# First attention of a two-part transformer kernel: the differential heads' start placed inside the memory product

**Trace summary.** One profiled execution on the slowest core, in us unless ns is written; L12 is line 12 of the kernel. 1 busy time (PEld: TensorE's weight loads), 2 busy tenths in 40 slices (PEclk: granted clock), 3 DMA queues, 4 the chain that ended last, 5 costly groups with the idle time before them and its releaser, 6 DMA issues.

```text
span 1517.1 us, 18745 instructions
## 1 busy us (share of the span) xinstructions
PE 1459.4 (96%) x7206; PEld 1199.5 (79%) x7206; DVE 1055.5 (70%) x1432; ACT 729.8 (48%) x1104; POOL 77.3 (5%) x133
## 2 busy tenths in 40 slices
PE   8998999999999999998899999999999989999998
PEld 7885777888887888888778888788888767788886
DVE  5797565886777777766487777877677678675544
ACT  6544544544355434364554334544345765554342
POOL 7200100000000000010000000000000000000000
PEclk9998999999999999999899999999999999899999
DMA  8861434687856978634368878587883610566560
GB/s 299 281 240 38 141 137 165 224 297 256 279 193 222 319 247 279 240 118 142 100 237 302 287 258 284 175 304 268 281 286 127 215 42 1 181 193 201 188 208 28
DMA packets 189087, 314.21 MB, mean 207 GB/s; under 512 B 6896, under 2 KB 100440, under 8 KB 189000
## 3 DMA queue, kind: packets, MB, share of 16 engines
q1 hardware_dynamic: 148800, 232.87, 46.2%
q10 hardware_dynamic: 38408, 75.65, 13.8%
q0 software_dynamic: 1792, 4.51, 0.9%
HBM read 311.92 MB, written 1.07 MB: 206 GB/s over the span
## 4 chain that ended last, share of the span: by engine, by line
PE 81%; DVE 8%; ACT 5%; POOL 3%; issue 2%; DMA 1%; POOLq 0%; ACTq 0%; DVEq 0%
PE ps L1167 24%; PE ps L1169 23%; PE ps L1168 23%; PE ps L1176 5%; PE ps L1496 2%; PE ps L1314 2%; PE ps L1442 1%; DVE wlo L1123 1%; DVE rmax L2331 1%; ACT whi L1104 1%; ACT sp L1860 1%; DVE tmp L2015 1%; POOL sp L2648 0%; DMA raw<-in_nsa_w_out 0%; DMA w2s<-in_nsa_cmp_w 0%
## 5 line engine op out<-in xcount | busy, mean ns | idle before, releaser
L1123 DVE TENSOR_TENSOR wlo<-raw,whi 128x2048 fp32r<-128x2048 f32 (+2 forms) x168 | 381.5, 2274 | 109.6 <-ACT whi L1104 109.3
L1167 PE MATMUL ps<-whi,aT 128*128 128x512 f32 (+3 forms) x1000 | 399.8, 400 | 7.0 <-DVE aTl L2003 4.0
L1169 PE MATMUL ps<-wlo,aT 128*128 128x512 f32 (+3 forms) x1000 | 388.4, 388 | 0.0
L1168 PE MATMUL ps<-whi,aTl 128*128 128x512 f32 (+3 forms) x1000 | 387.1, 387 | 0.0
L1104 ACT ACTIVATE whi<-raw 128x2048 fp32r<-128x2048 f32 (+2 forms) x166 | 314.1, 1896 | 35.5 <-PE ps L1169 28.0
L1167 PEld LDWEIGHTS ps<-whi,aT 128*128 128x128 f32 x1000 | 188.4, 188 | 50.4 <-issue 10.2
L1169 PEld LDWEIGHTS ps<-wlo,aT 128*128 128x128 f32 x1000 | 188.0, 188 | 39.6
L1168 PEld LDWEIGHTS ps<-whi,aTl 128*128 128x128 f32 x1000 | 188.7, 189 | 34.1
L1802 ACT ACTIVATE hT<-ps 128x256 fp32r<-128x256 f32 (+1 forms) x102 | 42.2, 413 | 342.3 <-PE ps L1176 342.3
L1167 PE MATMUL ps<-whi,hT 128*128 128x512 f32 (+1 forms) x364 | 141.2, 390 | 1.4 <-ACT z L1777 1.4
L1169 PE MATMUL ps<-wlo,hT 128*128 128x512 f32 (+1 forms) x364 | 138.4, 382 | 0.0
(11 more groups left out here) (271 smaller groups left out, 2047.8 us busy)
## 6 DMA issues: line engine op xcount, KB each, us to landing
raw<-in_ff_w SPq DMA_DIRECT2D x176, 512.0 KB, 4.9
raw<-in_ff_w SPq DMA_DIRECT2D x44, 1024.0 KB, 5.2
qT<-in_ada_w ACTq DMA_DIRECT2D x36, 1024.0 KB, 6.6
pT<-in_ada_w ACTq DMA_DIRECT2D x36, 1024.0 KB, 7.5
raw<-in_w_up SPq DMA_DIRECT2D x16, 1024.0 KB, 6.0
raw<-in_w_down SPq DMA_DIRECT2D x16, 1024.0 KB, 5.6
raw<-in_w_in SPq DMA_DIRECT2D x9, 1024.0 KB, 9.7
raw<-in_w_ckv SPq DMA_DIRECT2D x8, 1024.0 KB, 5.5
```

The lines of the kernel that those rows point to most:

```text
L1123: dve.tensor_tensor(lo_of(u), raw_of(u), hi_of(u).bitcast(F32), ALU.subtract).then_inc(w_lo, 1)
L1167: pe.matmul(out_ap, hi, w, start=start, stop=False)
L1168: pe.matmul(out_ap, lo, w, start=False, stop=False)
L1169: return pe.matmul(out_ap, hi, wl, start=False, stop=stop)
```

**Timings so far.**

| | before |
|---|---|
| median of 3 runs | 1512.7 us (1512.33 to 1513.07) |
| profiled execution, its own time | 1518.84 us |
| its span | 1517.1 us |
| TensorE busy | 1459.4 us (96%) |
| VectorE busy | 1055.5 us (70%) |
| ScalarE busy | 729.8 us (48%) |
| mean granted TensorE clock | 0.986 |

**Computes.**

```python
proj = h @ w_in[l]
qa, ka, va, qd, kd, vd = jnp.split(proj, splits, axis=-1)      # 512 128 128 512 512 512
qa, ka, qd, kd = rotated (rope)
out_a = sliding_window_sink_attention(qa, ka, va, sinks[l])    # 8 query heads of 64, 2 key heads, window 128
od = differential_attention(qd, kd, vd, lam)                   # 4 pairs of heads of 64; a = p0 - lam * p1
out_b = (rms_norm(od, g_diff[l]) * (1.0 - lam_init)).reshape(Bn, S, DIFF_OUT)
x = x + jnp.concatenate([out_a, out_b], axis=-1) @ w_out[l]
x = x + cross_attention(rms_norm(x, g_cross[l]), rms_norm(mem, g_mem[l]), w_cq[l], w_ckv[l], w_co[l])
...
mod = c_act @ ada_w[l] + ada_b[l]                              # modulation of the second part
```

**Modification.** The stage `qk1` is split in two. The first part, four rounds with the differential heads' q and k, is nested after unit 6 of the memory product (the one before the last), together with a new stage `attend_head`: the scores of groups 0 and 1, with their row maxima and exponentials. The second part, three rounds with the sliding-window q and k, comes in step 0 of the attention loop, and the scores of group 4 (the first sliding-window group) wait for it. The loop of the attention then skips the scores and the softmax starts that the head has done. The modulation gets room for 12 units rather than 16 during the input and memory products, so that two pieces begin there and not three; the third goes to later stages with the rest, and the flush of open pieces after the last unit of the memory product is gone. One probability buffer of a cross-attention group changes its place.

```diff
@@ turned @@
-        self.keys_turned = r[-2:]
+        self.keys_turned = r
@@ make_plan @@
-    p.ada_until(16)
+    p.ada_until(12)
...
-    p.linear(A["w_ckv"][0], D, 2 * D, "zc", "w_ckv", side=after_in, flush=7, lhs="ha")
-    p.turned("qk1", 7, ["A", "D", "A", "D", "D", "A", "D"])
     out = []
 
-    def attend(which, turned, w, gate, nest, k0=0):
-        groups = attention_groups(p, which)
+    heads = {}
+
+    def attend_head(which, turned, ahead):
+
+        heads[which] = dict(groups=attention_groups(p, which), ahead=ahead, turned=list(turned))
+        p.stage("attend_head", which=which, **heads[which])
+
+    def attend(which, turned, w, gate, nest, k0=0, late=None):
+        head = heads.get(which, dict(ahead=0))
+        groups = head.get("groups") or attention_groups(p, which)
         out[:] = [dict(p.out_begin(w, gate, k0), half=groups[len(groups) // 2 - 1])]
-        p.stage("attend", which=which, turned=turned, groups=groups, nest=attention_turns(p, groups, nest))
+        p.stage("attend", which=which, turned=turned, groups=groups, nest=attention_turns(p, groups, nest),
+                head=which in heads, ahead=head["ahead"], late=late)
...
-    attend("first", list(p.keys_turned), A["w_out"][0], None,
-           {4: diff(0)[0], 5: diff(0)[1], 6: diff(1)[0], 7: diff_end, 8: early(0), 9: early(1, 0), 10: first_end}, 4)
+    late = {}
+
+    def first_head():
+        p.turned("qk1", 4, ["A", "D", "A", "D"], rows="diff", roped=2)
+        attend_head("first", p.keys_turned, 2)
+
+    def first_rest():
+        p.turned("qk1", 3, ["A", "D", "A"], rows="swa", roped=2)
+        late[4] = p.keys_turned
+
+    p.linear(A["w_ckv"][0], D, 2 * D, "zc", "w_ckv", side=after_in, lhs="ha", inner={6: first_head})
+    attend("first", list(heads["first"]["turned"]), A["w_out"][0], None,
+           {0: first_rest, 4: diff(0)[0], 5: diff(0)[1], 6: diff(1)[0], 7: diff_end, 8: early(0), 9: early(1, 0), 10: first_end}, 4, late)
@@ probs @@
-        third = {"swa": z[:, 0, 768:1792], "diff": z[:, 0, 768:1792], "mla": zc[:, 1, 1024:2048]}
+        third = {"swa": z[:, 0, 768:1792], "diff": z[:, 0, 768:1792], "mla": zc[:, 1, 1024:2048], "cross": z[:, 0, 1024:2048]}
...
+            if n == 2 and g.get("second"):
+                return gbc[:, :]
@@ transposes, kind qk1 @@
-                for r in range(4):
+                diff = st["rows"] == "diff"
+                for r in (2, 3) if diff else (0, 1):
                     pair(z, 256 * r + (0 if r < 2 else 256), qT[:, 2 * r:2 * r + 2, :])
-                shared_keys(512, 0)
-                for r in range(2):
+                if not diff:
+                    shared_keys(512, 0)
+                for r in range(2 if diff else 0):
                     pair(z, 1280 + 256 * r, None)
@@ TensorE: scores and attend @@
-                def scores(g):
+                def scores(i):
+                    g = gs[i]
+                    for t in (st.get("late") or {}).get(i, ()):
+                        wait_emptied(pe, T, lambda j: t)
...
-                scores(gs[0])
+                if not st.get("head"):
+                    scores(0)
+                if st["kind"] == "attend_head":
+                    scores(1)
+                    return
                 for i in range(len(gs) + 3):
-                    if i + 1 < len(gs):
-                        scores(gs[i + 1])
+                    if i + 1 < len(gs) and not (i == 0 and st["head"]):
+                        scores(i + 1)
@@ ScalarE: attend @@
                 act.wait_ge(t_ready, st["turned"][-1] + 1)
+                if st["kind"] == "attend_head":
+                    for g in gs[0:st["ahead"]]:
+                        exps(g)
+                    return
                 for i in range(len(gs) + 3):
-                    if i < len(gs):
+                    if st["ahead"] <= i < len(gs):
                         exps(gs[i])
@@ VectorE: attend @@
                 dve.wait_ge(t_ready, st["turned"][-1] + 1)
+                if st["kind"] == "attend_head":
+                    for g in gs[0:st["ahead"]]:
+                        smax(g, None)
+                    return
                 for i in range(len(gs) + 3):
-                    if i < len(gs):
+                    if st["ahead"] <= i < len(gs):
                         smax(gs[i], gs[i - 3] if i >= 3 else None)
```

More of the change, by code:

```diff
@@ L1574, in _ @@
                          q_mla=turns_of, k_mla=turns_of, q_nsa=turns_of, k_nsa=turns_of, w_nsa=turns_of,
-                         o_T=turns_of, attend=attend, out_first=out_first, out_rest=out_rest, cmp_hid=cmp_hid, cmp_turn=cmp_turn, cmp_out=cmp_out)
+                         o_T=turns_of, attend=attend, attend_head=attend, out_first=out_first, out_rest=out_rest, cmp_hid=cmp_hid, cmp_turn=cmp_turn, cmp_out=cmp_out)
             for st in p.stages:
@@ L1925, in _ @@
                          q_mla=turns_of, k_mla=turns_of, q_nsa=turns_of, k_nsa=turns_of, w_nsa=turns_of, o_T=o_T,
-                         attend=attend, conv=conv, cmp_rows=cmp_rows, cmp_hid=cmp_hid,
+                         attend=attend, attend_head=attend, conv=conv, cmp_rows=cmp_rows, cmp_hid=cmp_hid,
                          out_first=out_first, out_rest=out_rest)
@@ L2538, in _ @@
                          q_mla=turns_of, k_mla=turns_of, q_nsa=turns_of, k_nsa=turns_of, w_nsa=turns_of, o_T=o_T,
-                         attend=attend, diff_sums=diff_sums, diff_scale=diff_scale, conv=conv, conv_taps=conv_taps, out_first=out_first,
+                         attend=attend, attend_head=attend, diff_sums=diff_sums, diff_scale=diff_scale, conv=conv, conv_taps=conv_taps, out_first=out_first,
                          out_rest=out_rest, cmp_rows=cmp_rows, cmp_hid=cmp_hid,
```

**Outcome.** The edit hardly moved the run time (-0.29%).

| | before | after |
|---|---|---|
| median of 20 runs each | 1513.08 us | 1509.38 us |
| ratio of the runs, 95% interval | | 0.9971 (0.9962 to 0.998) |
| span of the profiled execution | 1517.1 us | 1509.9 us |
| mean granted clock | 0.986 | 0.989 |

The ratio means 4.4 us less (3.0 to 5.7 us); the two medians lie 3.7 us apart.

A forecast was written before the change was run, and what follows sets the result against it. VectorE was taken to hold the attention from 127 to 154 us, after 13.8 us of flush, transposes and scores. Savings 1.5 + 1.5 + 2 + 0.5 = 5.5 us, less 0.5 given back: about 5 us, 1507.7 us, range 1504.0 to 1511.5.

The forecast's parts named there:

- The flush: Modulation-piece flush after the memory product: costs TensorE about 1.5 us (0.41 idle, 1.05 small matmuls), which goes.
- The order of rounds: Seven transpose rounds before the first attention, 7.1 us with gaps: three overlapping ready scores save 1.5 us.
- the wait for the exponentials: Before the third group's scores, TensorE's wait for the first exponentials, 0.52 us, goes; counted as 0.5 us.
- The last unit covering row maxima and exponentials: Memory product's last unit: its 5.6 us of matmuls cover row maxima and exponentials of two groups put ahead.
- The clock: Slow clock around the first scores, called the largest item: dense last unit partly keeping it up gives some 2 us.
- The piece: The modulation piece moved to later stages gives back an estimated 0.5 us.
- Slower because the last unit would run at half clock (1516 us): Pauses for four rounds ahead of the last unit drop the clock; its 5.6 us run half speed; chance of slower 0.07.
- Two readings of the profile before: Attention from 127 to 154 us held by VectorE, busy 22.42 of 27.00; memory product's last matmul ending near 115.8 us.

**Why the prediction was right in direction and size, and where its sum was wrong.**

The prediction forecast 5 us less (1507.7 us, range 1504.0 to 1511.5), mostly because TensorE's waits and a flush between the memory product and the first attention go. The measured time is 1509.38 us, 4.4 us less by the ratio (3.0 to 5.7). **The main cause:** between the second-to-last unit of the memory product and the third group's scores TensorE waits less, and the flush of the modulation piece (its last multiplications and sums over partitions) is gone. Filler matmuls, whose results nothing reads, were put into TensorE's waits in both kernels, and in the profiles of both the clock then stayed at its high level here. The stretch from the second-to-last unit to the second update of x behind the attention took 71.03 us without the change and 66.36 us with it, 4.67 us less. The last MLP, to which a modulation piece moved, takes 0.84 to 0.95 us of that back in every profile. What is left, 3.8 us, agrees with the times: with executions of equal granted clock compared, the change is worth an estimated 3.3 us (2.9 to 3.8).

- **The flush, taken for 1.5 us: right.** Without it the transposes start 11.03 us after the second-to-last unit begins, with it 12.54 us: 1.51 us.
- **The order of rounds and the wait for the exponentials, taken for 1.5 and 0.5 us: too small together, and wrongly shared out.** At full clock the two are worth 3.16 us (4.67 less 1.51). With the transposes, first scores and softmax starts put behind the last unit, and all else as in the change, the stretch to x was 68.47 us. So the order with the sliding-window rounds late gives 1.05 us (71.03 less 1.51 less 68.47), less than the 1.5 forecast, and the place ahead of the last unit gives the other 2.11 us (68.47 less 66.36). Missed was ScalarE's program order. Behind the last unit, TensorE stands 2.57 us because ScalarE does eight exponentials before it empties a transpose bank; ahead of it these run during the 5.5 us of the unit, and the wait is 0.31 us.
- **The last unit covering row maxima and exponentials: not needed.** The prediction made this the point of the move. With only the four transpose rounds ahead of the last unit, and scores and softmax behind it, the kernel took 1508.83 us, ratio 0.9967 (0.9955 to 0.998), not to be told from the change. Then the copies out of PSUM are what the unit covers, and TensorE's 1.69 us wait for them goes; in the change that wait remains. So there are two ways of using the cover. At full clock the one with only the transposes ahead was 0.72 us shorter to x (65.64 against 66.36, one profile each).
- **The clock, taken for 2 us as the largest item: wrong in its reason, and too large.** The prediction wanted the dense last unit to keep the clock up. The profile before has the granted clock at 0.50, the 1.2 GHz level, for 10.2 us from 123.1 us. Ahead of that came seven rounds of transposes, from 117.36 us, in which TensorE was busy 4.01 of 5.74 us. In the profile after it still falls behind the four rounds: the scores from 114.95 to 118.88 us ran at a mean of 0.57, and it was back at 1.00 (2.4 GHz) when the last unit began, so the unit had no part in it. Half clock cost the profiled kernel before 2.99 us to x (74.02 less 71.03) and the one after 1.61 us (67.97 less 66.36): 1.38 us of the pair's 6.05. But the clock differs from execution to execution. With only the piece moved, and the same seven rounds, the profile had 3.4 us of half clock; with the head behind the last unit it had none. The mean clock over whole executions was 0.9908 in the 20 runs of the kernel after and 0.9899 in 50 of the kernel before. At some 0.9 us for each 0.001 that makes an estimated 0.8 us, which is within its scatter. How often this stretch falls to half clock in either kernel stays open.
- **The piece, taken for 0.5 us given back: right in kind, too small.** It moved into the last MLP, which takes 193.86 to 193.97 us in the four kernels with the full change or most of it and 193.90 us with the piece moved alone, against 193.02 us without. With the piece alone moved the kernel took 1513.58 us, ratio 0.9999 (0.999 to 1.0008): 1.51 us saved and 0.88 lost is what that interval allows.
- **Slower because the last unit would run at half clock (1516 us): did not happen** in the profile; its 5.48 us ran at 1.00.
- **Two readings of the profile before were loose, and it did not matter.** From 127 to 154 us the attention was called held by VectorE (busy 22.42 of 27.00 us), but TensorE was busy 22.68 us of the same window; what was won ahead of it arrived whole all the same (5.93 of 6.05 us were won by the third group's row maximum). The last matmul of the memory product starts at 115.62 and ends near 116.0 us, not at 115.8.

So the number came out for partly other reasons than given: 1.2 us more than forecast from order and place, and less from the clock than the 2 us it was given.

The profiles are 7.2 us apart and the times 4.4 because the pair of profiles holds luck. Of the 7.2 us, 6.05 are in this stretch, 1.38 of them clock; 2.44 are in the latent and sparse attention, whose work the change leaves alone; and 0.85 and a 0.38 us later begin go off. Without the clock's 1.38 and the 2.44, 3.4 us remain. Sparse attention is where luck is largest. It took 158.39 us in the profile before (from 1152.13 to 1310.52) and 152.99 us in the profile of the kernel before with fillers, which stand in another stage. These are the clocks of the two, 0.96 without fillers and 0.99 with them:

```profile
1152.00:1310.00 158.00, 145.11 (x864) 117.79 (x863) 116.62 (x246) 98.07 (x239) 3.03 (x6) 0.96 0.27 88
```

```profile
1149.00:1302.00 153.00, 141.40 (x864) 115.04 (x864) 116.97 (x246) 98.03 (x239) 3.04 (x6) 0.99 0.29 93
```

**What to carry to other kernels.**

Work that bounces between TensorE and the engines that empty its banks (transposes, copies, softmax starts) was better placed just ahead of a dense stretch that does not need it: at full clock the place before rather than behind one 5.5 us unit was worth 2.1 us here, and moving the first four transpose rounds alone gained at least as much. Look at the program order of the engine that empties the banks too: eight exponentials ahead of one copy made the 2.57 us wait. When such stretches are compared, look at the granted clock of each first: compare profiles in which the stretch ran at full clock in both kernels (here with filler matmuls that fit the waits), or many executions, at equal mean clock. Two single profiles overstated this change by 2.8 us (7.2 against 4.4).

**What the runs showed of the hardware.**

The granted clock is not the same from one execution to the next: over 50 executions of the kernel before its mean lay between 0.984 and 0.994, and the time moved by about 0.9 us for each 0.001. In the stretch behind the transposes, one profile of each kernel without fillers showed 10.2 us at the 1.2 GHz level (before), 3.4 us (the modulation piece alone moved), 3.4 us (after), and none with the whole head behind the last unit or with only the transposes ahead of it. The length of a single wait did not tell them apart. Where the clock fell, no wait of TensorE had exceeded 1.7 us; with the head behind the last unit waits of 1.69 and 2.57 us passed at 1.00. The Trainium skill ("TensorE: Matmul & The Clock Gate", Part 1: The HAM clock gate) describes a gate with a half-rate and a full-rate state that watches recent activity and is not aligned with the kernel, so that the same kernel meets it at differing points. The trace agrees, with rows at 0.50 and 1.00 and mixed means such as 0.57 only where a window spans both.

With small fillers in the waits the clock was at 1.00 through the stretch in all three kernels profiled so. As two kernels without fillers stayed at 1.00 too, that the fillers kept it there is likely but not shown. Twelve of them in two waits cost no time: the rounds took as long as without them (7.12 against 7.11 us), and the stretch was 2.95 us shorter (25.91 against 28.86). Twenty were too many: the rounds took 8.69 us. A filler of 128x128 float32 took 0.22 to 0.24 us.
